# A hybrid decoder layer on eight cores: the chunk loop in a new order, the state decay on VectorE, one decay-sum product instead of two, and the first stage in steps of one tile

### What is the reference?

```python
h = rmsnorm(x, norm1)
q, k, v, z, xbc, dt_raw, g_a, g_b = split(h @ w_in)
# attention: window of 128 keys back, 8 heads over 2 kv heads, a sink per head
a_out = softmax([q k^T * scale, masked | sink]) v
# mixer: 4-tap causal conv and silu on xbc -> x, B, C;  dt = softplus(dt_raw + bias);  a = -exp(a_log)
for each chunk of 128 tokens, 16 heads of 64, 2 groups, state of 128:
    a_cs  = cumsum(dt * a)
    wmat  = (C B^T) * exp(a_cs[l] - a_cs[s])   (s <= l)
    y     = wmat (x dt) + C h * exp(a_cs) + x * d_skip
    h     = h * exp(a_cs[-1]) + B^T (x dt exp(a_cs[-1] - a_cs))
m_out = rmsnorm_per_group(y * silu(z)) * ssm_norm
x = x + (sigmoid(g_a) * (a_out @ w_oa) + sigmoid(g_b) * (m_out @ w_ob)) @ w_o
x = x + relu(rmsnorm(x, norm2) @ w_up)^2 @ w_down;   y = rmsnorm(x, final_norm)
```

### Which lines change?

In the first stage `walk` goes by steps of one tile: behind one q product (`q(T, p)`) come that tile's v, one block of attention, one turn and one norm. The copy out of PSUM into `hT` moves to ScalarE from tile 8 on. The weights come in three transfers with rows of 512, 256 and 16 numbers, and VectorE brings q's columns into their order with two copies. The constants that ScalarE waited for come behind the first four x tiles. z's weights are asked for after the norm of tile 8 instead of 11.

In the chunk loop `turn_x` and `states` come before `segs`, the exponentials behind the second pair's copy, and the turn of a sample state one chunk ahead. VectorE takes the state's decay, works by halves, and does `add_sample`'s first half, then both halves of `weights` (L1640 before, L1688 after), then the second half. The decay sums are one product: the heads stand in rows 16 to 31 of each third of `acs`, its rows 0 to 15 are set to one, and `md` has minus the unit rows there for good.

The weights moved behind the scaled output and half of the sample state, and the decay is new here. The diff, cut to its core:

```diff
@@ first stage
-            def walk(hn, ht, qkv, blk, z, samp):
+            def walk(hn, ht, q, k, v, blk, z, samp):
                 hn(0)
                 hn(1)
...
+                ht(0)
+                hn(2)
+                ht(1)
+                hn(3)
+                ht(2)
+                ht(3)
+                k(0)
+                v(0)
+                v(1)
+                hn(4)
+                v(2)
+                v(3)
...
+                for T in range(1, 4):
+                    for p in range(4):
+                        q(T, p)
+                        if p == 1:
+                            k(T)
+                        v(4 * T + p)
+                        blk(4 * T - 4 + p)
+                        if 4 * T + 4 + p < NTL:
+                            ht(4 * T + 4 + p)
+                        if 4 * T + 5 + p < NTL:
+                            hn(4 * T + 5 + p)
+                        if T >= 2:
+                            z(4 * T - 8 + p)
+                for g in range(4):
+                    q(4, g)
+                k(4)
+                v(16)
                 for i in range(4):
                     blk(12 + i)
+                    samp(i)
                     z(8 + 2 * i)
                     z(9 + 2 * i)
@@ SyncE
-                    e.dma_start(out=cb, in_=cstb).then_inc(*consts.up("b"))
                     load_x(0)
                     e.dma_start(out=nw, in_=vecs[:, 0, :]).then_inc(*nw_in.up("nw"))
                     load_x(1)
+                    e.dma_start(out=cb, in_=cstb).then_inc(*consts_b.up("b"))
+                    load_x(2)
+                    load_x(3)
                     e.dma_start(out=cf, in_=cstf).then_inc(*consts.up("f"))
@@ ScalarE
                     def ht(t):
+                        if t >= 8:
+                            rows = rows_of(t)
+                            act.wait_ge(filled, "h", t)
+                            e.copy(out=hT[:, :, t * 128:t * 128 + rows],
+                                   in_=bbank("h", t)[:, :].rearrange("p (a b) -> p a b", a=8)[:, :, 0:rows]).then_inc(*hkept_a.up(t))
@@ VectorE, in k(0)
+                            dve.wait_ge(wqkv_in, "dt")
+                            for kv in range(2):
+                                e.tensor_copy(out=wq[:, :, :, kv * 64:(kv + 1) * 64],
+                                              in_=wq_raw[:, :, kv * 256:(kv + 1) * 256].rearrange("p k (g d) -> p k g d", g=4)).then_inc(*wq_set.up(kv))
@@ GpSimd
-                    for g in range(4):
-                        for kv in range(2):
-                            e.dma_start(out=wq[:, :, g, kv * 64:(kv + 1) * 64], in_=wsrc[:, :, kv, g, :]).then_inc(*wqk_in.up(g, kv))
+                    e.dma_start(out=wq_raw, in_=w_in[:, 0:512].rearrange("(kc p) n -> p kc n", p=128)).then_inc(*wqkv_in.up("q"))
+                    e.dma_start(out=wkv[:, :, 0:256], in_=w_in[:, 512:768].rearrange("(kc p) n -> p kc n", p=128)).then_inc(*wqkv_in.up("kv"))
@@ mixer, decay sums
-                            e.matmul(out, lhsT=ONE96[:, c.rs], rhs=c.md[:, hs, :], start=True, stop=False)
-                            e.matmul(out, lhsT=c.acs, rhs=NEGI[:, hs].unsqueeze(2).to_broadcast([96, c.hq, c.R]), start=False, stop=False)
+                            e.matmul(out, lhsT=c.acs, rhs=c.md[:, hs, :], start=True, stop=False)
                             e.matmul(out, lhsT=idb[c.rs, c.rs], rhs=c.NEG.unsqueeze(1).to_broadcast([c.R, c.hq, c.R]),
                                      start=False, stop=True).then_inc(*seg_mm.up(ci, q))
@@ mixer, TensorE
+                    turn_h0(0)
                     for ci in CH:
                         ydiag(ci)
                         yoff(ci)
+                        if ci:
+                            turn_m(ci - 1)
                         if pair_of(ci, 0):
                             conv_proj(*pair_of(ci, 0))
-                        if ci:
-                            turn_m(ci - 1)
-                        if ci < 16:
-                            segs(ci + 1)
-                        if pair_of(ci, 0):
-                            conv_mm(*pair_of(ci, 0))
                         if ci < 16:
                             turn_x(ci + 1)
                             states(ci)
+                        if pair_of(ci, 0):
+                            conv_mm(*pair_of(ci, 0))
                         if pair_of(ci, 1):
                             conv_proj(*pair_of(ci, 1))
                         if ci < 16:
-                            turn_h0(ci)
+                            segs(ci + 1)
+                            sample_state(ci)
                         if pair_of(ci, 1):
                             conv_mm(*pair_of(ci, 1))
                         if pair_of(ci, 2):
                             conv_proj(*pair_of(ci, 2))
-                        if ci < 16:
-                            sample_state(ci)
+                        if ci < 15:
+                            turn_h0(ci + 1)
                         if pair_of(ci, 2):
                             conv_mm(*pair_of(ci, 2))
@@ mixer, VectorE
+                    def decay_state(ci):
+                        if ci:
+                            dve.wait_ge(hbf_set, ci - 1)
+                            dve.wait_ge(h_set, ci - 1, 1)
...
+                        dve.wait_ge(cu_exp, 1)
+                        e.tensor_tensor(out=heads(hst, 16), in0=heads(hst, 16), in1=Eall[:, 2, ci * 16:(ci + 1) * 16].unsqueeze(2).to_broadcast([128, 16, 64]),
+                                        op=ALU.mult).then_inc(*h_dec.up(ci))
@@ mixer, GpSimd
-                    e.memset(md, 0.0).then_inc(*zeroed.up("md"))
+                    e.tensor_copy(out=heads(md[0:96], 16), in_=NEGI.unsqueeze(2).to_broadcast([96, 16, 128])).then_inc(*zeroed.up("md"))
...
+                    pool.wait_ge(ac_lo, 4)
+                    pool.wait_ge(ac_mid, 4)
+                    for j in range(3):
+                        e.memset(acs[32 * j:32 * j + 16, :], 1.0).then_inc(*zeroed.up("one%d" % j))
+                    load_h0b(1)
```

436 lines of the change are left out of this document (219 added, 217 removed).

### Where does the old version spend its time?

The page is one execution under the profiler, slowest core; times in us unless marked ns, Lnnn a source line. Parts: engine busy times, 40 slices in busy tenths (PEclk is TensorE's granted clock), DMA queues, the critical chain, the costliest instruction groups (busy, mean ns, idle before and its releaser), DMA issues.

```text
span 1358.7 us, 24509 instructions; the slowest of 8 cores (1347.8 to 1358.7 us)
## 1 busy us (share of the span) xinstructions
PE 1199.8 (88%) x8044; PEld 652.4 (48%) x8044; DVE 656.4 (48%) x1169; ACT 502.0 (37%) x931; POOL 390.9 (29%) x493
## 2 busy tenths in 40 slices
PE   1779898868888887779999989999999999999995
PEld 0344545746666664334444445444444444444432
DVE  2457464247887887722222236343434344343356
ACT  2245354647777775422222225411121211111243
POOL 6117501002222223122332121323242332323342
PEclk9879799989999998789999999999999999999998
DMA  9459612103444448462440054503030320303023
GB/s 195 105 101 121 117 48 68 33 18 78 95 95 94 95 91 122 100 86 48 55 55 21 27 99 142 125 1 63 1 63 1 62 45 19 63 1 63 1 109 148
DMA packets 114255, 97.59 MB, mean 72 GB/s; under 512 B 38803, under 2 KB 95507, under 8 KB 114102
## 3 DMA queue, kind: packets, MB, share of 16 engines
q0 software_dynamic: 64592, 38.31, 21.8%
q1 hardware_dynamic: 49542, 57.73, 14.1%
HBM read 111.72 MB, written 24.43 MB: 100 GB/s over the span
## 4 chain that ended last, share of the span: by engine, by line
PE 52%; issue 1%; DVE 1%; DMA 1%; ACT 1%; POOL 0%; POOLq 0%; ACTq 0%; DVEq 0%; SPq 0%
PE bank L1981 17%; PE bank L2000 16%; PE bank L1922 4%; PE bank L1937 4%; PE bank L1932 4%; PE bank L1963 4%; PE bank L1927 2%; DMA arena<-xin 1%; DVE arena L2138 1%; PE bank L1950 1%; ACT arena L2076 0%; ACT arena L2048 0%; DVE arena L2101 0%; POOL arena L1888 0%; DVE arena L2124 0%
## 5 line engine op out<-in xcount | busy, mean ns | idle before, releaser
L2138 DVE TENSOR_TENSOR arena<-arena,bank 128x512 f32<-128x512 f32 (+1 forms) x272 | 185.3, 686 | 275.0 <-PE bank L2000 273.0
L1981 PE MATMUL bank<-arena 128*128 128x512 bf16 (+1 forms) x1280 | 237.1, 342 | 10.0 <-ACT arena L2048 10.0
L2000 PE MATMUL bank<-arena 128*128 128x512 bf16 (+1 forms) x1088 | 242.5, 380 | 0.5 <-DVE arena L2138 0.5
L2167 POOL TENSOR_TENSOR arena<-arena 128x512 bf16<-128x512 bf16 (+1 forms) x160 | 141.5, 889 | 281.4 <-ACT arena L2048 281.4
L2048 ACT ACTIVATE arena<-bank 128x512 bf16<-128x512 f32 (+1 forms) x160 | 83.2, 522 | 352.7 <-PE bank L1981 348.6
L1981 PEld LDWEIGHTS bank<-arena 128*128 128x128 bf16 x1280 | 108.8, 98 | 134.7 <-issue 14.6
L2000 PEld LDWEIGHTS bank<-arena 128*128 128x128 bf16 (+1 forms) x1088 | 106.8, 99 | 128.2 <-issue 5.4
L1218 PE MATMUL bank<-arena 128*128 128x256 bf16 x768 | 97.8, 284 | 5.5 <-PEq L408 4.2
L1218 PEld LDWEIGHTS bank<-arena 128*128 128x128 bf16 x768 | 77.0, 102 | 24.0 <-issue 9.1
L2174 POOL TENSOR_TENSOR arena<-arena 128x512 bf16<-128x512 f32 (+1 forms) x40 | 42.7, 1075 | 147.8 <-DVE arena L2091 114.4
L1229 PE MATMUL bank<-arena 128*128 128x256 bf16 x384 | 50.0, 272 | 31.8 <-ACT arena L1460 28.9
(11 more groups left out here) (225 smaller groups left out, 1785.6 us busy)
## 6 DMA issues: line engine op xcount, KB each, us to landing
arena<-xin SPq DMA_DIRECT2D x32, 512.0 KB, 5.5
arena<-sssm SPq DMA_DIRECT2D x16, 512.0 KB, 5.4
nss<-arena SPq DMA_DIRECT2D x16, 512.0 KB, 3.6
arena<-w_up POOLq DMA_DIRECT2D x8, 1024.0 KB, 8.9
arena<-w_down POOLq DMA_DIRECT2D x8, 1024.0 KB, 13.0
yout<-arena SPq DMA_DIRECT2D x16, 512.0 KB, 2.6
gzd<-arena SPq DMA_DIRECT2D x16, 256.0 KB, 2.2
arena<-sssm POOLq DMA_DIRECT2D x16, 256.0 KB, 4.7
```

The source lines that it names most:

```text
L1981: i = e.matmul(banks[6 + f % 2][:, 0:n], lhsT=wup[p % 2][:, kc, f * 128:(f + 1) * 128], rhs=hT[:, kc, c0:c0 + n], start=(kc == 0), stop=(k ...
L2000: i = e.matmul(banks[2 + m % 4][0:rows, :], lhsT=upT[k % 2][:, f, j0:j0 + rows], rhs=wdn[p % 2][:, f, half * 512:(half + 1) * 512], start= ...
L2138: e.tensor_tensor(out=x1[0:rows, t, hs], in0=x1[0:rows, t, hs], in1=banks[2 + m % 4][0:rows, :], op=ALU.add).then_inc(*x1_add.up(p, t, half))
L2167: e.tensor_tensor(out=upT[k % 2][:, f, 0:n], in0=rl[f % 2][:, 0:n], in1=rl[f % 2][:, 0:n], op=ALU.mult).then_inc(*up_set.up(k, f))
```

### What were the times without the change?

| | us |
|---|---|
| median of three runs | 1364.65 (1364.38 to 1366.09) |
| the profiled execution, its own time | 1360.28 |
| its span on the slowest core (core 5) | 1358.7 |
| TensorE busy | 1199.8 (88%) |
| VectorE busy | 656.4 (48%) |
| ScalarE busy | 502.0 (37%) |
| GpSimd busy | 390.9 (29%) |

### Did it help?

Change in run time: -3.2%.

The changed kernel takes 1322.78 us (median of 4 runs), the kernel before 1364.52 us beside it: a ratio of 0.968, 95% interval 0.962 to 0.974. Its profiled execution took 1313.27 us for a span of 1311.7, against 1360.28 and 1358.7: 47.0 us gained where the forecast had 75.5.

The account below looks back on a forecast made before the run. Prediction: a ring of waits, no full engine, bounds the chunk loop. Gains 27 + 8 + 28 + 12.5 = 75.5 us take the profiled 1360.3 to 1284.8, median 1289; own range 1275 to 1308, wider 1267 to 1328.

Parts of the forecast that it names:

- rival (a): All stages: rings interlock and each stage loses to uncounted waits; 34 us gained, 1330 us; chance 22%.
- Rival (c): Chunk loop: table loads cost a drain, 2.66 us a switch, 18.2 us a chunk; 1322 us; chance 2%.
- Stage one: First stage: 12 us from an earlier start plus 15 from the denser order, 27 us gained; bounds 10 and 42.
- I take 25 us for the start: First stage: start at 25 us, 12 us earlier, from three long-row weight transfers issued sooner; bounds 15 and 37.
- Prologue and chunk 0: Mixer's beginning: chunk 0 takes 17 us instead of 24.2, prologue shows 0.8 less; 8 us gained.
- Chunks 1 to 12: Chunk loop: 15.4 us a chunk instead of 17.76, 28 us gained; bounds 4 and 44.
- The ring of ScalarE's raw copy: Chunk loop: decay sums, ScalarE's copies, loads, exponentials and silu, then taps to the next `ydiag`; 15.1, taken as 15.4 us.
- The two other rings: Chunk loop: md's loads, 14.1 us a chunk, and the sample state's load, 30.5 us for two chunks.
- Chunks 13 to 16: Last chunks: waits for `h0T` go and md is late next; 57.6 us instead of 70.3, 12.5 gained; bounds 4 and 17.
- the md ring: Mixer: md's load waits for the last decay sum, then issue, landing and the next sum; 14.1 us a chunk.
- rival (d): Mixer: slower, as a late sample state stops `ydiag`; decides from a landing of 18 us instead of 5.3; chance 3%.
- a wait on `arena<-sssm` over 2 us: Sign that the forecast is wrong: VectorE waiting over 2 us for the sample state.

Follow-up runs that it names:

- e3: Changed kernel with k and v weights and dt issued ahead of q's weights, k's product waiting for these alone: 1314.28 us, ratio 0.963.
- e4: Changed kernel with k and v weights and dt ahead of q, SyncE holding constants and tiles 4 onward until they landed: 1317.88 us, ratio 0.964.
- e7: Changed kernel with the convolution's silu replaced by a plain copy with bias, so no table loads in the loop (results differ): 1315.45 us, ratio 0.964.
- e9: Changed kernel with sample states' loads and stores issued by GpSimd instead of SyncE, next stage's first weights in chunk 14: 1317.11 us, ratio 0.965.
- e5: Changed kernel with the next stage's first weights (five transfers, 1.75 MB) asked for one chunk later: 1314.31 us, ratio 0.964.

### Why was the prediction right in sign, and off by 34 us?

The forecast was 1289 us, the measurement 1322.8: inside the range, near its upper end, where rival (a) stood, and slower than the forecast's own range of 1275 to 1308. The profiled execution is off by less, 28.5 us (1284.8 for 1313.27); it was the fastest of the four. Rival (c) has 1322 us too, by chance: its loop would be 18.2 us a chunk. Rival (a) had about the right size (1330) with other parts: it put the loss into the loop (16.6 us a chunk), and the loop was the term that nearly held. The working, step by step:

**Stage one, 27 us forecast, 14.4 measured.** The failed step is "I take 25 us for the start": it was 33.7, 8.7 us of the 12.6 missed, inside the bounds of 15 and 37. The transfers were issued 7 us earlier and landed 7 us earlier, as said. What the step had wrong is the landing itself: 25 us needs one of some 21 us behind the issue at 3.6, and it stayed at 30.0, the figure of the earlier trace rows, with longer rows and fewer transfers. And of the 7 us only 3.4 show, since the first product had not waited for these weights before. e3 and e4 price the rest of the step: with the start at 24.5 or 22.9 us, 3.0 and 6.1 us are left at the first scores, because tile 4's square and scale, behind the constants and the same queues, then end last. So a start at 23 to 25 us would have been worth 6 to 9 us (3.3 and 3.0 or 6.1), not 12: the forecast took every microsecond of an earlier start as kept. Behind the start the order gave 11.0 us on the core shown and 13.2 by the medians (7 to 13 with the spread of either stage), for 15 forecast: first group 21.0 us (18 forecast), second 24.0 (23), the two groups with z 66.7 (70), the rest 65.9 (62.6).

**Prologue and chunk 0, 8 us forecast, 6.4 measured.** Chunk 0 took 17.8 us for 17; the prologue gave nothing of its 0.8. In e7 chunk 0 fell by 1.9 us without the two loads, so ScalarE's ring bounds it.

**Chunks 1 to 12, 28 us forecast, 23.6 measured.** 15.8 us a chunk on the core shown, 15.65 by the medians, for 15.4. Some 4.6 us of the gain is clock, which the forecast counted in by starting from 17.76 instead of the undisturbed 17.38: before, three of the twelve chunks held a stretch of 3.4 us at the lower level and took 18.9 to 19.0 us; the changed loop has none. The ring of ScalarE's raw copy was the right one. It is 15.6 us, the length of the typical chunk on every core, and it stays so in e9, where the wait for the sample state is gone. The rest comes from single chunks in which the state is late, up to 17.1 us. The two other rings were close to their forecast: the sample state's 31.2 us for two chunks in e7 (2 x 15.58) for 30.5, and md's an estimated 14.7 for 14.1, its issue 10.95 for 10.96 and the rest of it 0.7 longer. VectorE's parts came as forecast: decay 1.22 us, scaled outputs 0.75 each, 14.0 us of work a chunk (167.87 over 12) for 14.0.

**Chunks 13 to 16, 12.5 us forecast, 0.1 measured.** By the forecast's own clock (chunk 13's `ydiag`, at 477.13 us, is 0) the decay sums of 14, 15 and 16 should start at 6.1, 20.2 and 34.2; they started at 6.3, 29.7 and 45.3, and the end came at 70.5 for 57.6. The failed step is the second: 9.3 us lost in chunk 14. The sum took the md ring's 14.1 us there. It left out the 7.12 us of raw rows that TensorE does in chunk 13, ahead of the next `ydiag`, and the late sample state, 4.4 us behind them. The latter is rival (d)'s mechanism, with 15.7 us from the issue to VectorE's start for its price's 18, in one chunk instead of all. e5 gets 3.8 us back by moving the transfers that caused it; e9 moves them one chunk further still and gets nothing, as md then lands late. They cost what they meet, and the forecast had nothing for them. The rest is md, 1.5 us at chunk 16 (15.6 for 14.1), and 1.8 us behind. TensorE's clock is part of this as well: 0.70 for 0.80, and it was busy 46.9 us for 45.1 with twelve products less. What that alone costs no run separates. That the waits for `h0T` would go was right; TensorE waited for L1688, md and the raw rows in their place.

**The drain of a table load** (rival c). The changed kernel, ScalarE, in the loop:

```profile
374.57 1.28 ACT L1525 ACT_TABLE_LOAD   x1
375.86 1.57 ACT L1525 ACTIVATE arena<-bank 128x512 bf16<-128x512 f32 x3
```

0.01 us between load and exponential, as in the earlier trace rows, and in chunk 0, where that path is bound, taking both loads away gave 1.9 us, less than the 2.56 of the loads themselves. By itself the second would not rule a drain out, as another wait may end last there. The rule of the Trainium skill (ScalarE: Activation LUTs, What ACT_TABLE_LOAD costs) of 2.66 us a switch does not hold on this path; the measured 1.28 does.

**Of the signs named**, k near 25 us and the mixer near 199 failed (33.7 and 211.3), `yoff` 15.4 us apart, 0.7 us a scaled output, 1.2 for the decay held or nearly held, and the warning "a wait on `arena<-sssm` over 2 us" came: 3.5 in the loop, 10.1 in the last chunks.
